# Time transforms of a Hyena and Fourier mixer split into even and odd steps

## What was changed

A table over time is kept at half its width: time steps are split into even and odd ones (`b:T:NT` picks the steps of parity `b`), each parity has one matmul with a table of 128 by 128, and the two output halves are the sum and the difference of the two results. The even result of the Hyena spectra and of the Fourier branch is copied out of PSUM by ScalarE, and VectorE forms sum and difference, in place. For the inverse, VectorE forms sum and difference of the product's halves first, and each parity of the output is one accumulation of two matmuls. The filters' spectra are left as even and odd results by the matmuls, and VectorE combines all four of them at the head of its merge stage. The six tables shrink from 512 to 256 columns. TensorE's wait for the Fourier branch's rows is now ahead of the first `hyena_turn`, behind `branch_of(0)`.

```diff
-("cs", NT * T), ("ss", NT * T), ("ict", NT * T), ("ist", NT * T), ..., ("cl", NT * T), ("sl", NT * T)
+("cs", NT * P), ("ss", NT * P), ("ict", NT * P), ("ist", NT * P), ..., ("cl", NT * P), ("sl", NT * P)
 # filter_rows, fnet_columns, hyena_turn: the operand over time
-fc[:, b * P:(b + 1) * P]   z[:, ZFN + g, b * P:(b + 1) * P]   z[:, c, b * P:(b + 1) * P]
+fc[:, b:T:NT]              z[:, ZFN + g, b:T:NT]              z[:, c, b:T:NT]
 # spectrum(i), the filters
-for m in range(NT):
-    for b in range(NT):
-        last = mm(ps[:, 6 + m, :], const2(("cs", "ss")[ri])[:, b, m * P:(m + 1) * P], pq(b, o, ri),
-                  start=b == 0, stop=b == NT - 1)
+for b in range(NT):
+    last = mm(ps[:, 6 + b, :], const2(("cs", "ss")[ri])[:, b, :], pq(b, o, ri), start=True, stop=True)
 # fnet_rows
-for g in range(4):
-    for i, (b, table) in enumerate((b, t) for b in range(NT) for t in range(2)):
-        last = mm(ps[:, 4 + g // 2, (g % 2) * T:(g % 2 + 1) * T], ab[:, b, g, table * P:(table + 1) * P],
-                  const2(("cl", "sl")[table])[:, b, :], start=i == 0, stop=i == 3)
+for b in range(NT):
+    for g in range(4):
+        for table in range(2):
+            last = mm(ps[:, 4 + b, g * P:(g + 1) * P], ab[:, b, g, table * P:(table + 1) * P],
+                      const2(("cl", "sl")[table])[:, b, :], start=table == 0, stop=table == 1)
 # hyena_spectrum(o)
 for ri, table in enumerate(("cs", "ss")):
-    for m in range(NT):
-        for b in range(NT):
-            last = mm(ps[:, 4 + 2 * ri + m, :], const2(table)[:, b, m * P:(m + 1) * P], vt[:, b, :],
-                      start=b == 0, stop=b == NT - 1)
+    for b in range(NT):
+        last = mm(ps[:, 4 + 2 * ri + b, :], const2(table)[:, b, :], vt[:, b, :], start=True, stop=True)
 # hyena_inverse(o)
 for c in range(NBR):
-    for i, (r, m) in enumerate((r, m) for r in range(2) for m in range(NT)):
-        last = mm(ps[:, 4 + c // 2, (c % 2) * T:(c % 2 + 1) * T], yy[:, r, m, c * P:(c + 1) * P],
-                  const2(("ict", "ist")[r])[:, m, :], start=i == 0, stop=i == 3)
+    for b in range(NT):
+        for r in range(2):
+            o_ = (c % 2) * T + b * P
+            last = mm(ps[:, 4 + c // 2, o_:o_ + P], yy[:, r, b, c * P:(c + 1) * P],
+                      const2(("ict", "ist")[r])[:, b, :], start=r == 0, stop=r == 1)
 # TensorE's order
-pe.wait_ge(sem("fnet_in"), 2)
 ml_turn()
 pe.wait_ge(sem("ml_yT"), 1)
 branch_of(0)
+pe.wait_ge(sem("fnet_in"), 3)
 hyena_turn(0)
 # ScalarE: new; the copy of all of fnet_rows' result becomes fnet_even
+def hyena_even(o):      # called behind gate_sigmoid(2) and behind gate_sigmoid(5)
+    act.wait_ge(sem("hy_spec"), o + 1)
+    ac(vt, ps[:, 4:8:2, :], ACT.Copy).then_inc(sem("hy_rows"), 1)
+def fnet_even():
+    act.wait_ge(sem("fnet_mm"), 2)
+    ac(z[:, ZFN:ZFN + 4, 0:P], ps[:, 4, :].rearrange("p (g n) -> p g n", g=4), ACT.Copy).then_inc(sem("fnet_in"), 1)
 # VectorE
+def fnet_halves():
+    dve.wait_ge(sem("fnet_in"), 2)
+    even, odd = z[:, ZFN:ZFN + 4, 0:P], ps[:, 5, :].rearrange("p (g n) -> p g n", g=4)
+    v.tensor_tensor(z[:, ZFN:ZFN + 4, P:T], even, odd, ALU.subtract)
+    v.tensor_tensor(even, even, odd, ALU.add).then_inc(sem("fnet_in"), 1)
+def sum_and_difference(low, high):
+    v.tensor_tensor(low, low, high, ALU.add)
+    fence()
+    return v.scalar_tensor_tensor(high, high, -2.0, low, ALU.mult, ALU.add)
+def filter_halves():
+    dve.wait_ge(sem("spectra_in"), 4)
+    sum_and_difference(kf[:, :, :, 0:DBR], kf[:, :, :, DBR:2 * DBR])
 # hyena_products(o): ahead of the products, and behind them
-dve.wait_ge(sem("hy_spec"), o + 1)
+dve.wait_ge(sem("hy_rows"), 2 * o + 2)
+spec, even = ps[:, 4:8, :].rearrange("p (r h) n -> p r h n", r=2), region(R_VT, 2, DBR)
+v.tensor_tensor(spec[:, :, 0, :], even, spec[:, :, 1, :], ALU.add)
+v.tensor_tensor(spec[:, :, 1, :], even, spec[:, :, 1, :], ALU.subtract)
+fence()
 ...
-v.tensor_tensor(yy[:, 1, :], yy[:, 1, :], flat_vt, ALU.subtract).then_inc(sem("hy_y"), 1)
+v.tensor_tensor(yy[:, 1, :], yy[:, 1, :], flat_vt, ALU.subtract)
+fence()
+sum_and_difference(yy[:, :, 0:DBR], yy[:, :, DBR:2 * DBR]).then_inc(sem("hy_y"), 1)
 # hyena_out(o)
-v.scalar_tensor_tensor(vt4[:, c, :], ps[:, 4 + c // 2, (c % 2) * T:(c % 2 + 1) * T],
-                       kn[:, o * NBR + c:o * NBR + c + 1], vt4[:, c, :], ALU.mult, ALU.add)
+turns = ps[:, 4 + c // 2, (c % 2) * T:(c % 2 + 1) * T].rearrange("p (b n) -> p n b", b=NT)
+rows = vt4[:, c, :].rearrange("p (n b) -> p n b", b=NT)
+v.scalar_tensor_tensor(rows, turns, kn[:, o * NBR + c:o * NBR + c + 1], rows, ALU.mult, ALU.add)
 # VectorE's order
+fnet_halves()
+filter_halves()
 conv_hy(6, 7, 10)
 merge(0)
 hyena_products(0)
```

More of the change, by code:

```diff
@@ L48 @@
 _at = 0
-for _n, _w in (("ident", P), ("ones", P), ("strips", 20), ("tneg", NT), ("cs", NT * T), ("ss", NT * T), ("ict", NT * T),
-               ("ist", NT * T), ("ccsc", 2 * P), ("cl", NT * T), ("sl", NT * T), ("causal", NT * T),
+for _n, _w in (("ident", P), ("ones", P), ("strips", 20), ("tneg", NT), ("cs", NT * P), ("ss", NT * P), ("ict", NT * P),
+               ("ist", NT * P), ("ccsc", 2 * P), ("cl", NT * P), ("sl", NT * P), ("causal", NT * T),
                ("upto", NT * T), ("from", NT * T), ("negsel", 2 * NH), ("gsel", P), ("inv", 12), ("zero", 8), ("quarter", 4), ("eps", 1)):
@@ L159, in shape_constants, with by_parity @@
     w = np.outer(np.arange(T), 2 * np.arange(T) + 1) * (math.pi / (2 * T))
[L160 to L163, removed]
+    def by_parity(a):
+        return a.reshape(P, NT, T)[:, :, 0:P]
+    put("cs", by_parity(np.cos(w)))
+    put("ss", by_parity(np.sin(w)))
+    put("ict", by_parity(np.cos(w)).transpose(2, 1, 0) / T)
+    put("ist", by_parity(-np.sin(w)).transpose(2, 1, 0) / T)
     f = np.outer(np.arange(P), np.arange(P)) * (2 * math.pi / P)
@@ L166, in shape_constants @@
     g = np.outer(np.arange(T), np.arange(T)) * (2 * math.pi / T)
-    put("cl", rows(np.cos(g) / math.sqrt(T * P)))
-    put("sl", rows(-np.sin(g) / math.sqrt(T * P)))
+    put("cl", by_parity(np.cos(g) / math.sqrt(T * P)))
+    put("sl", by_parity(-np.sin(g) / math.sqrt(T * P)))
     low = np.tril(np.ones((T, T)))
@@ L182, in shape_constants @@
     put("gsel", gsel)
-    put("tneg", -t.reshape(NT, P).T)
+    put("tneg", -t.reshape(P, NT))
     inv = [1.0 / (500000.0 ** (np.arange(0, r, 2, dtype=np.float32) / r)) for r in (16, 8)]
@@ L510, in build @@
         n_filled = E2 * SLOT_N // T
-        fetch = [blob[:, CONST[name][0]:CONST[name][0] + D] for name in ("cs", "ict")]
+        fetch = [blob[:, CONST[name][0]:CONST[name][0] + D] for name in ("cs", "ccsc")]
         hot1 = region(R_HOT, 2, NT, E1)
@@ L785, in filter_rows @@
                 for n in range(2):
-                    last = mm(ps[:, bank + n, :], fc[:, b * P:(b + 1) * P], fw3[:, (2 * o + n) * 512:(2 * o + n + 1) * 512],
+                    last = mm(ps[:, bank + n, :], fc[:, b:T:NT], fw3[:, (2 * o + n) * 512:(2 * o + n + 1) * 512],
                               start=True, stop=True)
@@ L1114, in fnet_columns @@
                     for g in range(4):
-                        last = mm(ps[:, 4 + 2 * b + g // 2, (g % 2) * T:(g % 2 + 1) * T], z[:, ZFN + g, b * P:(b + 1) * P], const("ccsc"),
+                        last = mm(ps[:, 4 + 2 * b + g // 2, (g % 2) * T:(g % 2 + 1) * T], z[:, ZFN + g, b:T:NT], const("ccsc"),
                                   start=True, stop=True)
@@ L1133, in hyena_turn @@
                     for c in range(NBR):
-                        last = nc.tensor.transpose(ps[:, 4 + b, c * P:(c + 1) * P], z[:, c, b * P:(b + 1) * P], ident)
+                        last = nc.tensor.transpose(ps[:, 4 + b, c * P:(c + 1) * P], z[:, c, b:T:NT], ident)
                 last.then_inc(sem("hy_t"), 1)
             def hyena_spectrum(o):
-                pe.wait_ge(sem("hy_rows"), o + 1)
+                pe.wait_ge(sem("hy_rows"), 2 * o + 1)
                 for ri, table in enumerate(("cs", "ss")):
-                    for m in range(NT):
-                        for b in range(NT):
-                            last = mm(ps[:, 4 + 2 * ri + m, :], const2(table)[:, b, m * P:(m + 1) * P], vt[:, b, :],
-                                      start=b == 0, stop=b == NT - 1)
+                    for b in range(NT):
+                        last = mm(ps[:, 4 + 2 * ri + b, :], const2(table)[:, b, :], vt[:, b, :], start=True, stop=True)
                 last.then_inc(sem("hy_spec"), 1)
@@ L1951, in _ @@
             gate_sigmoid(0)
-            act.wait_ge(sem("fnet_mm"), 2)
-            ac(z[:, ZFN:ZFN + 4, :], ps[:, 4:6, :].rearrange("p b (a n) -> p (b a) n", a=2), ACT.Copy).then_inc(sem("fnet_in"), 1)
+            fnet_even()
             gate_sigmoid(1)
@@ L1957, in _ @@
             hyena_rows(0)
-            for n in range(2, 5):
+            gate_sigmoid(2)
+            hyena_even(0)
+            for n in range(3, 5):
                 gate_sigmoid(n)
             hyena_rows(1)
-            for n in range(5, 12):
```

(3 more changed lines are left out.)

## What the kernel has to compute

```python
def hyena_filter(L, lp):                     # L = 256, two filters of 512 channels
    ...
    k = jnp.concatenate([fwd, jnp.zeros_like(fwd[:1]), jnp.flip(bwd[1:], axis=0)], axis=0)
    k = k * lax.rsqrt(jnp.sum(k * k, axis=0, keepdims=True) + EPS)
    return jnp.fft.rfft(k, axis=0)

def fft_longconv(u, kf, skip):
    L = u.shape[1]
    uf = jnp.fft.rfft(u, n=2 * L, axis=1)
    y = jnp.fft.irfft(uf * kf[None], n=2 * L, axis=1)[:, :L]
    return y + u * skip

def hyena_branch(zh, grid, lp):
    u = dwconv_grid(zh, lp["hy_conv_w"], lp["hy_conv_b"], grid).astype(jnp.float32)
    v, x1, x2 = jnp.split(u, 3, axis=-1)
    ...
    z = x1 * fft_longconv(v, kf[:, 0], skip[0])
    return x2 * fft_longconv(z, kf[:, 1], skip[1])

def fnet_branch(zf):
    u = zf.astype(jnp.float32).reshape(B, L, FN_GROUPS, FN_GROUP_W)
    y = jnp.fft.fft2(u, axes=(1, 3), norm="ortho").real
    return y.reshape(B, L, D_BR)
```

## The kernel as it stood

| | |
|---|---|
| time, median of 3 runs | 1897.56 us (1893.09 to 1898.65) |
| the profiled execution: its own time, its span | 1896.96 us, 1894.9 us |
| PE busy | 1821.8 us (96%) |
| PEld (weight loads) busy | 1016.0 us (54%) |
| DVE busy | 658.5 us (35%) |
| ACT busy | 292.0 us (15%) |
| chain that ended last | PE 89%, DVE 5%, DMA 3% |

### One profiled run, no edit

The page is one execution under the profiler, slowest core; times in us unless marked ns, Lnnn a source line. Parts: engine busy times, 40 slices in busy tenths (PEclk is TensorE's granted clock), DMA queues, the critical chain, the costliest instruction groups (busy, mean ns, idle before and its releaser), DMA issues.

```text
span 1894.9 us, 34995 instructions
## 1 busy us (share of the span) xinstructions
PE 1821.8 (96%) x15496; PEld 1016.0 (54%) x15496; DVE 658.5 (35%) x1567; ACT 292.0 (15%) x677; POOL 22.7 (1%) x37
## 2 busy tenths in 40 slices
PE   5999989999899999999999999999999999999997
PEld 2654767886543555577765555344444444343443
DVE  3766772622332375422332753111011111111023
ACT  3221121001211234100001342000000000000001
POOL 0100000000000000000000000100000000000000
PEclk9999999999999999999999999999999999999999
DMA  9968743353697432677763423899999999999995
GB/s 357 372 236 296 269 149 110 132 181 113 275 421 327 150 135 89 222 254 255 267 223 114 169 112 134 314 409 419 411 419 411 417 411 407 420 411 416 409 413 213
DMA packets 154590, 533.34 MB, mean 281 GB/s; under 512 B 9856, under 2 KB 34784, under 8 KB 120272
## 3 DMA queue, kind: packets, MB, share of 16 engines
q1 hardware_dynamic: 149360, 509.15, 69.5%
q0 software_dynamic: 3152, 15.48, 2.3%
q10 hardware_dynamic: 1920, 6.38, 0.9%
HBM read 525.08 MB, written 9.04 MB: 282 GB/s over the span
## 4 chain that ended last, share of the span: by engine, by line
PE 89%; DVE 5%; DMA 3%; DVEq 1%; ACT 1%; issue 1%; SPq 0%; ACTq 0%; POOL 0%
PE ps L1410 24%; PE ps L1422 12%; PE ps L1223 8%; PE ps L1580 8%; PE ps L1087 4%; PE ps L1205 4%; PE ps L1235 4%; PE ps L890 4%; PE ps L1281 3%; PE ps L1102 2%; PE ps L1314 1%; PE ps L755 1%; DMA ring<-in_ada_w 1%; PE ps L697 1%; PE ps L1273 1%
## 5 line engine op out<-in xcount | busy, mean ns | idle before, releaser
L1410 PE MATMUL ps<-ring,arena 128*32 128x512 f32 (+1 forms) x4608 | 459.1, 557 | 0.0
L1410 PEld LDWEIGHTS ps<-ring,arena 128*32 128x32 f32 x4608 | 149.2, 110 | 293.8 <-issue 288.9
L1422 PE MATMUL ps<-ring,arena 128*32 128x256 f32 x4224 | 232.1, 379 | 0.0
L1422 PEld LDWEIGHTS ps<-ring,arena 128*32 128x32 f32 x4224 | 137.5, 110 | 98.5 <-issue 12.0
L3017 DVE TENSOR_TENSOR arena<-arena,ps 128x256 f32<-128x256 f32 (+1 forms) x72 | 26.9, 373 | 390.7 <-ACT arena L2077 390.7
L1580 PE MATMUL ps<-ring,hT 128*128 128x512 f32 (+1 forms) x384 | 154.9, 554 | 1.5 <-DVE hT L2326 1.5
L1223 PE MATMUL ps<-hT,ring 128*128 128x256 f32 x704 | 153.8, 380 | 0.7 <-DVE hT L2326 0.7
L1223 PEld LDWEIGHTS ps<-hT,ring 128*128 128x128 f32 x704 | 133.9, 190 | 23.2 <-issue 5.7
L1580 PEld LDWEIGHTS ps<-ring,hT 128*128 128x128 f32 x384 | 69.2, 190 | 68.8 <-issue 66.9
L1087 PE MATMUL ps<-hT,ring 128*128 128x256 f32 x384 | 86.6, 385 | 3.8 <-DMA ring<-in_w_branch 3.8
L890 PE MATMUL ps<-hT,ring 128*128 128x256 f32 x384 | 88.1, 383 | 0.8 <-DVE hT L2326 0.8
(11 more groups left out here) (421 smaller groups left out, 1675.1 us busy)
## 6 DMA issues: line engine op xcount, KB each, us to landing
ring<-in_gate_up SPq DMA_DIRECT2D x160, 1024.0 KB, 13.9
ring<-in_down SPq DMA_DIRECT2D x104, 1024.0 KB, 15.0
ring<-in_gate_up_last SPq DMA_DIRECT2D x64, 768.0 KB, 13.8
ring<-in_w_ada SPq DMA_DIRECT2D x48, 768.0 KB, 6.1
ring<-in_w_in SPq DMA_DIRECT2D x36, 768.0 KB, 7.2
ring<-in_ada_w SPq DMA_DIRECT2D x24, 768.0 KB, 10.8
ring<-in_w_ada SPq DMA_DIRECT2D x24, 512.0 KB, 7.2
ring<-in_w_in SPq DMA_DIRECT2D x12, 1024.0 KB, 7.4
```

The costliest lines, as they stand in the source:

```text
L1410: last = mm(ps[32 * q:32 * q + 32, base + t_, 0:2 * n], src[:, k, 32 * t_:32 * t_ + 32], w[:, q], start=k == 0, stop=k == KD - 1)
L1422: last = mm(ps[32 * q:32 * q + 32, bank + t_ // 2, (t_ % 2) * 256:(t_ % 2 + 1) * 256], rows[:, t_, o:o + 32], cells[:, cell, r * D + q * 2 ...
```

## A guess before measuring

TensorE was taken to bound the merge stage. Savings of 7.0 + 9.6 + 5 = 21.6 us, less 1 us of waiting, gave about 20 us net: 1877 us, range 1869 to 1887.

## Measured

The edit saved 1.2% of the run time.

The changed kernel took 1874.36 us (median of four runs, 1868.00 to 1877.21) against 1896.58 us before (four runs, with one more beside the changed kernel): a ratio of 0.9876, 95% interval 0.9862 to 0.9890, so 22.2 us less. The profiled execution took 1873.18 us with a span of 1871.2 us, 23.7 us less than the span before.

The account below looks back on a forecast made before the run.

Parts of the forecast that it names:

- The merge stage's matmuls: Merge stage on TensorE: two spectra calls lose 3.5 us each, three transforms going to 128 columns 3.2 us each.
- The longer chain on VectorE: Spectrum to inverse: ScalarE copy and four VectorE operations add about 6 us, just filling the slack; 1 us waiting.
- The filter sums ahead of the convolution: On VectorE ahead of the convolution: about 5 us of sums, delaying it where VectorE is idle for 20 us.
- The filter spectra: Four filter spectra, about 3.6 us each, lose half: 7.2 us, 5 kept because VectorE and DMA also set the pace.
- The way to no gain: Slower strided reads, stalls over 8 us at both inverses, nothing from filter passes: near 1900 us; chance of slower 0.03.

## Review

### Why the prediction was right

The kernel became 22.2 us faster, where 20 us were forecast (1877 us; measured 1874.36 us, ratio 0.9876 with an interval of 0.9862 to 0.9890). The main cause is TensorE's time in the merge stage: with every matmul of the five time transforms there issued twice and all else as changed, the kernel took 1892.2 us, which gives back 17.8 us of the 22.2 us. In the traces this put back 17.6 us of TensorE's time, where the change had taken away 16.8 us.

**The merge stage's matmuls.** The prediction took 3.5 us off each of two spectra and 3.2 us off each of three transforms whose streams go from 256 to 128 columns, 16.6 us in all. The starts of the groups in the trace gave 3.43 us and 3.32 to 3.34 us, 16.8 us, and the stretch as a whole became 16.7 us shorter. The price of 128 columns was read before the change from another group, whose 16 records lasted 1.95 us, so 3.9 us for 32; by the distance to the next group, 1.79 us, it is 3.58 us, and that is what the transforms then took (3.57 and 3.60 us). Half the columns cost nearly half the time, 0.112 us for 0.216 us a record, so the weight loads of these transforms, whose number did not change, did not become the limit.

**The longer chain on VectorE.** The prediction said that one copy and four more operations, about 6 us, just fill the slack of 6 us between the products and the inverse, and put 1 us of waiting. The copy took 1.02 us and the operations 1.22 to 1.23 us each; the last one ended at 328.68 us, and the inverse began at 328.80 us. TensorE's weight loads waited 0.3 us for both calls together and its matmuls not at all, so the 1 us of waiting was not there. That this is the edge, and not slack left over, was shown by lengthening the chain: with four more operations in each call, 5.1 us, TensorE waited 4.97 and 4.96 us at the two inverses, and the kernel took 1892.12 us. The Trainium skill, VectorE: DVE Perf Modes, section "The TRN2 errata — SBUF-src ops pay a fixed extra latency per instruction", gives (N + 151) / 0.96 ns for an f32 tensor-tensor operation of N elements; by that an estimate is 1.22 us for 1024 and 2.29 us for 2048 elements, and the trace agrees with 1.23 us and 2.29 us.

**The filter sums ahead of the convolution.** The prediction had about 5 us of them in VectorE's idle time. They took 2.29 us twice, the convolution of the next channels ended at 305.94 us, and the merge behind it was done at 306.77 us, before ScalarE's next gate at 311.76 us, which waited for TensorE and not for VectorE. TensorE did not wait for these sums.

**The filter spectra.** This is the term that was right only as an order of size. The prediction kept 5 of 7.2 us because VectorE and DMA also set the pace there. In the traces TensorE waits for both in this part. The wait for DMA, for the first merge weights, took up none of the saving: it was 3.78 us before the change and 0.68 us after it. The wait for VectorE's sum of the conditioning rows near 122 us did: it was 1.19 us before and 2.90 us after, so 1.7 us of the saving turned into idle time. What the prediction did not see is that the longer wait cost twice: the granted clock from 118 to 140 us fell from 1.00 to 0.92, down to half speed (1.2 GHz) just behind the wait, and the matmuls there lost another 1.7 us (2.72 us against 1.99 us for the next spectrum, and 8.04 us against 7.03 us). With these spectra issued twice the wait was 1.18 us, the clock was 1.00, and the stretch from the first of them to the first matmul behind the last took 3.4 us more, while the median rose by 6.8 us (1881.17 us). So this part is worth between 3.4 and 6.9 us; the runs do not settle it more closely. That fits the 5.5 us (2.7 to 8.2) of gain that stayed when only the merge stage's time was put back.

**Smaller tables.** The prediction counted nothing for them. With as many bytes loaded as before the kernel took 1874.43 us, so the median shows no gain from them. The trace shows the work up to the merge stage 1.2 to 1.7 us later and the span 0.9 us longer; an effect of that size is below what the medians resolve.

**The way to no gain.** The feared stall of over 8 us at each inverse, with no gain from the filters, did not come; the strided reads of weights and PSUM had next to no price (VectorE's reads of the inverse's result took 1.66 us for four, as before, the transposes of strided steps 1.11 us for 1.04 us, and the Fourier branch's first matmuls with strided weights, in the two traces that have them at full clock, 3.70 us for 3.69 us). But the edge was near: with four more VectorE operations in each chain the kernel took 1892.12 us, which gives back 17.8 us of the 22.2 us.

**Luck, and what stays open.** That the total came so near has a part of luck. By the traces the changed kernel lost 2.4 us ahead of the filter spectra, where the granted clock between 30 and 41 us was about 0.7 and not 1.00, and gained 2.6 us behind the merge stage, in code that the change does not touch; the prediction had neither, and they cancel. The early loss is in four of the five traces of the changed kernel and its edits; the fifth, with the same code up to there, ran at 1.00. So the change does not force it; whether it makes it likelier is open, as there is one trace of the kernel before. The 2.6 us are not clear of spread: from the gate rows, at 413.28 us before and 392.19 us after, to the end of the span the kernel before took 1481.6 us, and the changed kernel and its four edits, with one and the same code there, 1478.3 to 1482.1 us.

### What to carry to other kernels

On a stage where one engine is busy without a gap, price a saved matmul by the distance between the starts of two groups in the timeline, for exactly the column count that is left; here the sum so priced, 16.8 us, came out at 16.7 us. Then lay the lengthened chain of the other engine beside the work that hides it: here 6 us of new operations met 6 us of slack, and 5 us more at each of two calls cost 14.6 us in that stage. Where a saving only lets TensorE arrive earlier at a wait, it brings less than its size: the wait grows, and the clock behind it may fall.

### What the hardware showed that was not expected

A wait of TensorE can cost more than its length. Behind waits of 4.97 and 4.96 us, 32 records of 128 columns took 5.46 and 6.45 us where they take 3.77 us at full clock; the granted clock was 0.53 and 0.50 in the first 2.4 to 2.5 us, that is 1.2 GHz of 2.4 GHz. Behind a wait of 2.90 us it fell as well (0.52 from 125.7 to 127.8 us after the change), while behind a wait of 1.19 us at the same place it stayed at 1.00. Between 1.19 and 2.90 us it went either way. At about 272 to 287 us TensorE waits for VectorE and then for the first merge weights; this is the group behind the first of these waits, after the change and then with the merge stage's matmuls issued twice, which changes nothing up to there:

```profile
274.44 5.38 PE L1116 MATMUL ps<-blob,arena 128*128 128x256 f32 x16 [2.63 <-DVE arena L2568]
```

```profile
273.39 3.70 PE L1116 MATMUL ps<-blob,arena 128*128 128x256 f32 x16 [2.64 <-DVE arena L2568]
```

Before the change this group also ran at full speed behind 2.63 us, in 3.69 us, and the loss came behind the second wait (3.78 us), where a group of 7.17 us took 8.86 us. So the length of a wait alone did not settle it, and a difference of some 1.7 us between two traces can come from there. The Trainium skill, TensorE: Matmul & The Clock Gate, section "HAM oscillation — how this bites in real kernels", has the same picture: a wait for data throttles the engine again, and the work behind it starts cold. The traces here agree for the waits near 5 us and for the one of 2.90 us; for those of 2.63 and 2.64 us they show both.
